# Split weights moved by 32 bytes in each partition, w_down's tiles by a further 160 bytes

## What was changed

Each partition's `w_hi` and `w_lo` begin 32 bytes later. A buffer's pitch grows from 1024 to 1088 elements. Tiles of w_down, but for the last two of the first half, are written 40 elements (160 bytes) into their buffer and read from there. 224 bytes are put in behind `w_lo`, so that what follows keeps its place modulo 256 bytes; it lies 2304 bytes higher. To make room, some buffers of the scratch region are packed closer, in steps of 1024 bytes. No instruction is added or taken out, and the waits stay.

```diff
+DOWN_SHIFT = 40
+WPITCH = WCOLS + 64
...
+        self.shift = DOWN_SHIFT if chunk.kind == "down" else 0
...
+        if half == 0:
+            for tile in p.tiles[-2:]:
+                tile.shift = 0
...
-        w_hi = fixed("w_hi", [P, N_SPLIT, WCOLS], F32R)
-        w_lo = fixed("w_lo", [P, N_SPLIT, WCOLS], F32R)
+        cursor[0] += 32
+        w_hi = fixed("w_hi", [P, N_SPLIT, WPITCH], F32R)
+        w_lo = fixed("w_lo", [P, N_SPLIT, WPITCH], F32R)
+        cursor[0] += 224
...
-        o += 4160
+        o += 4160 - 2048
...
-        mask = at("mask", [P, TOK_TILES, T], BF16, o + 3072)
-        ahead = at("ahead", [P, TOK_TILES, T], F32, o + 4096)
+        ahead = at("ahead", [P, TOK_TILES, T], F32, o + 3072)
+        mask = at("mask", [P, TOK_TILES, T], BF16, o + 5120)
...
-        gates = at("gates", [P, 4, T], F32, o + 14336)
+        gates = at("gates", [P, 4, T], F32, o)
...
-                e.activation(w_hi[:, buf, a:b], stage[:, slot, a:b], ACT.Copy).then_inc(w_hi_made.up(n, h), 1)
+                e.activation(w_hi[:, buf, tile.shift + a:tile.shift + b], stage[:, slot, a:b], ACT.Copy
+                             ).then_inc(w_hi_made.up(n, h), 1)
...
-                    e.tensor_tensor(w_lo[:, buf, a:b], stage[:, slot, a:b], as32(w_hi[:, buf, a:b]), ALU.subtract
+                    to = slice(tile.shift + a, tile.shift + b)
+                    e.tensor_tensor(w_lo[:, buf, to], stage[:, slot, a:b], as32(w_hi[:, buf, to]), ALU.subtract
...
-                wh, wl = w_hi[:, buf, :], w_lo[:, buf, :]
+                wh, wl = (w[:, buf, tile.shift:tile.shift + WCOLS] for w in (w_hi, w_lo))
```

## The computation

```python
m = jnp.square(jax.nn.relu(h @ w_up[l])) @ w_down[l]     # 2048 -> 8192 -> 2048
x = x + rmsnorm(m, g[3])
...
gates = jax.nn.sigmoid((h @ w_gate[l]).reshape(B, S, N_BRANCHES, D) + b_gate[l])
mixed = jnp.sum(gates * up, axis=2) @ w_out[l]
```

## The kernel as it stood

| what | us |
|---|---|
| time, median of 3 (lowest to highest) | 1926.78 (1926.69 to 1927.05) |
| profiled execution's own time | 1925.28 |
| span of the profiled execution | 1923.5 |
| TensorE busy, matmul | 1905.1 (99%) |
| TensorE busy, weight load | 1835.3 (95%) |
| VectorE busy | 1166.1 (61%) |
| ScalarE busy | 964.3 (50%) |

### Its profile

How to read it: one execution, slowest core, us unless ns; L and a number is a source line. 1 busy time by engine, 2 the same in 40 slices (tenths; PEclk the granted TensorE clock), 3 DMA queues, 4 the chain that set the end, 5 groups by cost and what they waited for, 6 DMA issues and landing times.

```text
span 1923.5 us, 34492 instructions
## 1 busy us (share of the span) xinstructions
PE 1905.1 (99%) x15098; PEld 1835.3 (95%) x15098; DVE 1166.1 (61%) x1381; ACT 964.3 (50%) x1213; POOL 0.2 (0%) x4
## 2 busy tenths in 40 slices
PE   8999999999999999999999999999999999999997
PEld 8999999999999999999999999999988899998886
DVE  6777767766766756555556555775544445554544
ACT  6777755654344544444444445555444445444442
POOL 0000000000000000000000000000000000000000
PEclk9999999999999999999999999999999999999999
DMA  8566566666645666666665656576666566665553
GB/s 270 176 195 190 186 215 184 200 187 185 181 137 161 197 192 196 196 193 193 194 193 184 207 193 193 161 222 177 189 194 193 190 193 191 197 195 189 194 189 130
DMA packets 191606, 365.62 MB, mean 190 GB/s; under 512 B 11320, under 2 KB 17760, under 8 KB 191328
## 3 DMA queue, kind: packets, MB, share of 16 engines
q1 hardware_dynamic: 189728, 360.59, 61.1%
q10 hardware_dynamic: 1728, 2.83, 0.4%
HBM read 361.27 MB, written 2.11 MB: 189 GB/s over the span
## 4 chain that ended last, share of the span: by engine, by line
PE 99%; DVE 0%; DMA 0%; issue 0%; ACT 0%; DVEq 0%; ACTq 0%
PE acc L1960 93%; PE misc L1960 6%; DMA vec<-in_vec 0%; PE misc L2284 0%; PE misc L2261 0%; DVE y L1812 0%; ACT w_hi L820 0%; DVE tmp L1812 0%; DVE y L1767 0%; ACT u_hi L828 0%; DVE squares L1360 0%; DVE w_lo L1311 0%; DVE tmp L1800 0%; DVEq L510 0%; DVE u_hi L1508 0%
## 5 line engine op out<-in xcount | busy, mean ns | idle before, releaser
L1311 DVE TENSOR_TENSOR w_lo<-stage,w_hi 128x1024 fp32r<-128x1024 f32 (+1 forms) x681 | 827.7, 1221 | 678.3 <-ACT w_hi L820 677.5
L820 ACT ACTIVATE w_hi<-stage 128x1024 fp32r<-128x1024 f32 (+1 forms) x681 | 715.2, 1057 | 778.8 <-PE acc L1960 743.4
L1960 PE MATMUL acc<-u_hi,w_hi 128*128 128x256 f32 x3056 | 849.2, 278 | 7.5 <-DVE w_lo L1311 7.1
L1960 PE MATMUL acc<-u_hi,w_lo 128*128 128x256 f32 x3056 | 846.1, 277 | 0.0
L1960 PE MATMUL acc<-u_lo,w_hi 128*128 128x256 f32 x3056 | 845.3, 277 | 0.0
L1960 PEld LDWEIGHTS acc<-u_hi,w_hi 128*128 128x128 f32 x3056 | 574.7, 188 | 10.6 <-DVE w_lo L1311 7.1
L1960 PEld LDWEIGHTS acc<-u_hi,w_lo 128*128 128x128 f32 x3056 | 574.8, 188 | 0.0
L1960 PEld LDWEIGHTS acc<-u_lo,w_hi 128*128 128x128 f32 x3056 | 573.6, 188 | 0.0
L1960 PE MATMUL acc<-w_hi,hid_lo 128*128 128x512 f32 x512 | 201.7, 394 | 0.0
L1960 PE MATMUL acc<-w_lo,hid_hi 128*128 128x512 f32 x512 | 200.7, 392 | 0.0
L1960 PE MATMUL acc<-w_hi,hid_hi 128*128 128x512 f32 x512 | 198.7, 388 | 0.0
(11 more groups left out here) (269 smaller groups left out, 2081.5 us busy)
## 6 DMA issues: line engine op xcount, KB each, us to landing
stage<-in_w_up SPq DMA_DIRECT2D x128, 512.0 KB, 3.8
stage<-in_w_down SPq DMA_DIRECT2D x128, 512.0 KB, 4.5
stage<-in_w_in SPq DMA_DIRECT2D x104, 512.0 KB, 3.6
stage<-in_w_gate SPq DMA_DIRECT2D x96, 512.0 KB, 3.8
stage<-in_a_in SPq DMA_DIRECT2D x63, 512.0 KB, 4.3
stage<-in_w_branch SPq DMA_DIRECT2D x48, 512.0 KB, 4.5
stage<-in_a_out SPq DMA_DIRECT2D x32, 512.0 KB, 4.2
stage<-in_ple_gate SPq DMA_DIRECT2D x32, 512.0 KB, 4.7
```

Source lines behind the costliest of these rows:

```text
L820: e.activation(w_hi[:, buf, a:b], stage[:, slot, a:b], ACT.Copy).then_inc(w_hi_made.up(n, h), 1)
L1311: e.tensor_tensor(w_lo[:, buf, a:b], stage[:, slot, a:b], as32(w_hi[:, buf, a:b]), ALU.subtract).then_inc(w_lo_made.up(n, h), 1)
L1960: return e.matmul(o_, lhs, rhs, start=start, stop=stop, skip_group_check=True)
```

## A guess before measuring

The prediction took TensorE to bound the kernel and only matmul pace to change: 1926.8 - 10.6 (down tiles) - 4 (wide tiles) = 1912 us. The range was 1872 to 1938 us, with 0.64 for faster.

## On the chip

The kernel now needs 2.1% more time.

The changed kernel takes 1971.36 us (median of 4, 1970.35 to 1972.14) against 1926.74 us: a ratio of 1.0214, with a 95% interval of 1.0186 to 1.0241. It is 2.1% slower, or 44.6 us. In the comparison made beside the first four experiments 7 of 9 runs of the kernel before took 1935 to 1936 us at the same clock, for a cause that no run shows, so the ratios given there come out too low by some 0.4%, and the times are better set against 1926.7 us.

What follows compares the result with a forecast made beforehand.

Steps and rivals of the forecast that it cites:

- TensorE bounds the kernel and the splits are hidden: Whole kernel: TensorE is 99% of the chain, ScalarE waits 743 us for it, so slightly slower splits cost nothing.
- The term for the wide tiles: 32 bytes under wide tiles' stationary weights: guessed 0.3 ns saved in each of 12,900 matmuls, 4 us.
- The reading of `xc`: Matmuls on `xc`: moving operand at 128 instead of 64 modulo 256 bytes makes each take 120 ns, 7 ns more.
- The down tiles: w_down matmuls: moving weights go from 128 to 64, saving 7 ns in each of about 1,512, 10.6 us.
- The strongest rival: Down tiles: both operands at one place modulo 256 lose 7 to 13 ns each, about 1942 us; slower overall given 0.24.

Runs made afterwards that it cites:

- the first four experiments: Change without the 32 bytes: 1923.54 us; kernel before with 32 bytes alone: 1979.28; with TensorE's weight reads alone 8 elements further: 1984.09; change with 64 bytes: 1984.73.

## Looking back

### Why the prediction was wrong

Words used here: in a wide matmul the split weights are the stationary operand and 256 columns of activations move; in a down matmul (w_down) the hidden activations are stationary and 512 columns of split weights move. The distance is how far the start of the stationary operand lies behind that of the moving one, modulo 256 bytes. A pace is the time from the start of one matmul to the start of the next. `xc` are the activations of 192 matmuls early in the kernel.

**What happened.** The main cause of the 44.6 us is the 32 bytes ahead of the split weights. They change the distance between the stationary weights and the moving activations of a wide matmul from 64 to 96 bytes, and in most of the kernel each such matmul then takes 117.3 ns in place of 113.3. Nearly 13,000 of them take about 50 us more; the shifted w_down tiles give 3 us back. With the 32 bytes taken out and all else kept the kernel took 1923.54 us; with them alone 1979.28 us; with weights and activations moved by 32 bytes together 1925.64 us, as before.

**TensorE bounds the kernel and the splits are hidden: right.** Its busy time grew by 46.3 us, as much as the span, and ScalarE's wait for it grew from 743.4 to 791.9 us. When only TensorE's reads of the wide weights were moved by 32 bytes and all writes left, the kernel took 1984.09 us, so the writes at the new places are not needed for the loss.

**The term for the wide tiles: wrong, and this decided the sign.** The prediction had no row for the 32 bytes and put them at 0.3 ns saved per matmul, "between nothing and the 6 ns that are there to win". Measured are 4.0 ns lost. The failed step is that guess at one side only: the rows also showed 256-column matmuls at 120 ns (`xc`), 7 ns slower than the others, so there was as much to lose as to win. At 12,900 matmuls that is 90 us (86 by the exact paces, 120.0 against 113.3). The upper bound of 1938 us left no room for it. Bounding the term on both sides would have given a range of some 1850 to 2010 us, an estimate from these same rows.

**The reading of `xc`: the number right, its meaning wrong.** That the matmuls on `xc` take 120 ns was put down to the moving operand's own place, 128 instead of 64 modulo 256. But `xc` and the weights both lay at 128, at distance 0, while in other wide matmuls they lay 64 apart. Two things differed in that row, and the prediction took the first. With the weights 64 bytes further, most matmuls on `xc` fell from 119.6 to some 114 ns though `xc` had not moved modulo 256; with weights and `xc` moved together they stayed at 119.6. The row that spoke against the own place, six matmuls with weights moving from 128 in 0.68 us (113 ns), was given to a rival. It is also the better half of its kind: of the 16 such sixes in the kernel before, eight take 0.68 us and eight 0.71 (118 ns).

**The down tiles: right direction by luck, wrong size.** Forecast were 7 ns saved in each, 10.6 us, because their moving weights go from place 128 to 64. Measured are 2.2 ns and 3.2 us. The reason given fell, since the own place does not count; what changed was the distance, from 192 to 0, and at 256 columns distance 0 is the slowest. Nothing in the rows told that 512 columns would go the other way.

**The strongest rival: half right.** It said that both operands at the same place cost most, and therefore that down tiles would lose 10 to 20 us, ending at about 1942 us. For 256 columns it is true: with all weights at the activations' place wide matmuls took 120.0 ns and the kernel 2000.16 us. For 512 columns it is not: down matmuls at distance 0 are the fastest seen. So the rival named a relation between the operands, which is the right kind of cause, but charged it to the wrong tiles; it gave the 32 bytes no price either.

**All paces measured**, by the distance:

| distance | 256 moving columns | 512 moving columns |
|---|---|---|
| 0 | 120.0 ns (all weights at the activations' place; `xc` before) | 226.7 ns (after) |
| 32 | 118.3 ns (`xc` after) | not seen |
| 64 | 113.3 ns, in places 117.8 (before) | not seen |
| 96 | 117.3 or 118.7 ns (after), one stretch at 120.0 with the reads alone moved | not seen |
| 128 | 118.7 ns, in places 120.0 (64 bytes in place of 32) | not seen |
| 160 | 119.5 ns (96 matmuls with weights moving, after) | 233.3 ns |
| 192 | 113.6 or 118.1 ns (the same 96, before); 117.9 (`xc`, all weights at 64) | 228.9 ns (before) |

**What the table does not say: one distance can have two paces.** Both appear in one run at the same addresses modulo 256. The kernel before has a stretch of 430 wide matmuls of w_up at 117.8 ns between stretches at 113.3. PE's windows in it (busy, matmuls, granted clock, DMA share, GB/s):

```profile
1130.00:1170.00 40.00, 40.00 (x355) 1.00 0.58 188
1215.00:1255.00 40.00, 40.00 (x342) 1.00 0.62 204
1340.00:1380.00 40.00, 40.00 (x355) 1.00 0.63 186
```

In all these traces the mean pace of 24 wide matmuls, past the first 24 of a stretch, stays the same to some tenths of a ns as long as nothing comes between them, for up to 4,991 in a row; it changes only where the stream is broken, by a wait or by matmuls of another shape. Here it changed after one start that came 153 ns after the last instead of 113. With weights and activations moved together, the same stretch goes at 117.8 ns again. In the changed kernel the second half of w_up and several shorter stretches go at 118.7 ns and most others at 117.3; with the 32 bytes alone the second half of w_up goes at 117.3. So the distance goes with the paces that occur (no long stretch at distance 96, 128 or 0 reaches 113.3 ns), and which of them is taken changes at the breaks. The 1.4 ns more with the reads alone moved are the slower of the two paces of distance 96.

**What stays open.** What picks the pace at a break is not shown. Neither is the modulus: multiples of 256 bytes do not matter, since the wider pitch (17 x 256) and the higher regions (9 x 256) changed nothing, but whether distances 128 apart differ rests on 1.3 ns between 0 and 128. Why the distance counts at all is not shown either; that a weight load and the matmul that runs beside it disturb each other's reads of SBUF would fit, but no run separated the load from the matmul. The page "TensorE: Matmul & The Clock Gate" of the Trainium skill says under "Step-by-step: what each phase is for" that the moving operand and the weight load have independent read ports, and that loading the next weights does not steal SBUF read bandwidth from the running matmul. The runs do not measure bandwidth and so neither bear this out nor refute it; they show only that moving the weights alone takes the pace from 113.3 to 120.0 ns.

### What to carry to other kernels

In a stream of weight load and matmul pairs, compare the starts of the stationary and the moving operand modulo 256 bytes, and treat the distance as something to measure: here it was worth up to 6.7 ns in each matmul of 256 columns, 73 us or 3.8% of the kernel between the distances 64 and 0. Moving both operands together by 32 bytes changed nothing; moving one changed the pace of nearly all of them, and the best distance for one shape was not that of another. Read a pace from several stretches before it is called the price of a layout, since one layout can show two. Where a per-matmul price has no row, bound it on both sides by the slowest and the fastest row of that shape, and multiply.

### What the runs showed of the hardware that was not expected

- The pace goes by the distance between the operands, not by alignment to 32 or 64 bytes: stationary weights at 160 ran at 113.3 ns with activations at 96 and at 117.3 ns with activations at 64, both at the full granted clock.
- The mean pace takes few values, held over hundreds of matmuls: 113.3, 117.3, 117.8, 118.7 or 120.0 ns for 256 columns in long stretches; at 2.4 GHz these are 272, 281.6, 282.7, 284.8 and 288 cycles, so 16 to 32 more than the columns. Single steps vary more, from 115 to 122 ns in one stretch at 118.7.
- At the same distance the pace can switch between two such values where the stream is broken, and stays there until the next break.
- 512 moving columns pay 32 cycles at distance 0 (226.7 ns are 544 cycles), as many as 256 columns do there. The extra time is not a fixed share of the columns.
